# Three edits to the order of work in an RWKV loop: output products, evictions, and the bank pair of one column group

## The diff under test

Four places change. The third group (v1) goes to PSUM banks 2 and 3 instead of 4 and 5; the sums of the bonus of quarter 1, which use banks 2 and 3, then wait for its eviction, and the first scores, which use banks 5 and 6, wait only for the eviction of k1. In the slots of the loop proper VectorE evicts a finished group ahead of the side steps; in the preparation the order stays. On TensorE the output products of chunks 1 and 2 leave the first step: chunks 0 and 2 are issued behind the second step's state products, chunk 1 ahead of those of the third, behind the wait for the state.

```diff
@@ -374,7 +374,7 @@
 
     def side_pair(n):
 
-        return 2 if n in (0, 2) else 0
+        return {0: 2, 2: 1}.get(n, 0)
 
     LOOP_ROWS, GROUP_END = rows_by_slot()
     LAST_ROWS = GROUP_END[-1]
@@ -2256,10 +2256,12 @@
                 for n, s in LO_SLOT.items():
                     if s == now[0]:
                         lo(uc + n, n % 4)
+                if now[0] in GROUP_END and now[0] >= PRE:
+                    leave_loop(GROUP_END.index(now[0]))
                 for steps in side:
                     for _ in range(3 if now[0] < PRE else 2):
                         next(steps, None)
-                if now[0] in GROUP_END:
+                if now[0] in GROUP_END and now[0] < PRE:
                     leave_loop(GROUP_END.index(now[0]))
                 now[0] += 1
 
@@ -2911,6 +2913,7 @@
                 pe.wait_ge(S["bo_scaled"], 2 * q + 2)
                 if q:
                     pe.wait_ge(S["kk_max"], q + 1)
+                    pe.wait_ge(S["evicted"], gc + 3)
                 else:
                     pe.wait_ge(S["evicted"], g0 + 4)
                 for j in range(2):
@@ -3073,7 +3076,7 @@
                     if i:
                         pe.wait_ge(S[f"rw_end_{x}"], i)
                     elif x == 0:
-                        pe.wait_ge(S["evicted"], gc + 3)
+                        pe.wait_ge(S["evicted"], gc + 1)
                     if tt == 0:
                         pe.wait_ge(S["q_ready"], 3 * q + 3)
 
@@ -3159,9 +3162,10 @@
                         pe.wait_ge(*dve_at("mt", i))
                         by_head(t_b, rhs_part(1), AT_ST, 64)
                         by_head(tok(kv, 0), tok(kv, 1), AT_ST, 64)
-                        by_head(rhs_part(1), t_rbt, AT_Y, RC, chunks=(1, 2))
-                        by_head(tok(kv, 1), tile_of(RKT[x]), AT_Y, RC, chunks=(1, 2))
                     pe.wait_ge(S[f"rw_s_{x}"], 10 * (i // 3) + 1 + 3 * tt + c)
+                    if c == 2:
+                        by_head(rhs_part(1), t_rbt, AT_Y, RC, chunks=(1,))
+                        by_head(tok(kv, 1), tile_of(RKT[x]), AT_Y, RC, chunks=(1,))
                     for p in range(2):
                         for e in range(2):
                             at = AT_Y + RC * p
@@ -3176,8 +3180,8 @@
                                            stop=True, skip_group_check=True)
                     mm.then_inc(done, 1)
                     if c == 1:
-                        by_head(rhs_part(1), t_rbt, AT_Y, RC, chunks=(0,))
-                        by_head(tok(kv, 1), tile_of(RKT[x]), AT_Y, RC, chunks=(0,))
+                        by_head(rhs_part(1), t_rbt, AT_Y, RC, chunks=(0, 2))
+                        by_head(tok(kv, 1), tile_of(RKT[x]), AT_Y, RC, chunks=(0, 2))
 
             for _ in range(PRE):
                 fill()
```

## The program it belongs to

```python
def short_conv_group(zc, conv_w):
    gate_b, gate_c, hx = jnp.split(zc, 3, axis=-1)
    return gate_b * causal_dwconv_2(gate_c * hx, conv_w)
...
    def step(s, inp):
        r_t, w_t, k_t, v_t, a_t, b_t = inp
        sa = jnp.einsum('bhvk,bhk->bhv', s, a_t)
        s = s * w_t[:, :, None, :] + sa[..., None] * b_t[:, :, None, :] + v_t[..., None] * k_t[:, :, None, :]
        y_t = jnp.einsum('bhvk,bhk->bhv', s, r_t)
        return s, y_t
...
        n = rmsnorm(h, g_pre_mix)
        z = n @ w_in
        y_conv = short_conv_group(z[..., :CONV_COLS], conv_w)
        y_rwkv = rwkv7_group(z[..., CONV_COLS:], mu_rwkv, w_decay_up, w0, a_up, a0, g_up,
                             k_k, k_a, r_k, ln_x_w, ln_x_b)
        mix = jnp.concatenate([y_conv, y_rwkv], axis=-1) @ w_out
```

## Where the time went without the edit

| | |
|---|---|
| median of 3 runs | 2524.96 us (2523.26 to 2527.8) |
| the profiled execution | 2524.76 us, span 2522.9 us |
| TensorE matmul busy | 2477.2 us (98%), 25657 instructions |
| TensorE weight loads | 2383.9 us (94%) |
| VectorE busy | 1664.7 us (66%) |
| ScalarE busy | 1204.5 us (48%) |
| DMA | 420.56 MB, mean 167 GB/s |
| chain of waits | TensorE 93%, VectorE 4%, ScalarE 2% |
| loop with stages | from 1275.3 us, last stage's matmuls at about 1610 us |

### Its profile

The page is one execution under the profiler, slowest core; times in us unless marked ns, Lnnn a source line. Parts: engine busy times, 40 slices in busy tenths (PEclk is TensorE's granted clock), DMA queues, the critical chain, the costliest instruction groups (busy, mean ns, idle before and its releaser), DMA issues.

```text
span 2522.9 us, 60898 instructions
## 1 busy us (share of the span) xinstructions
PE 2477.2 (98%) x25657; PEld 2383.9 (94%) x25657; DVE 1664.7 (66%) x2172; ACT 1204.5 (48%) x1447; POOL 70.3 (3%) x74
## 2 busy tenths in 40 slices
PE   8999999999999999999999999999999999999998
PEld 7988999999999999999989899999999999999996
DVE  6776667666666666678765565566766655666666
ACT  5646545544445444455633323345544444444444
POOL 2000000000000000003100000001000000000000
PEclk9999999999999999999999999999999999999999
DMA  6555545655556556556543333345665565555653
GB/s 208 167 146 143 161 156 177 201 184 183 187 177 190 182 184 190 184 175 179 168 119 103 98 100 103 104 150 167 196 188 182 185 191 184 186 188 183 186 180 134
DMA packets 397820, 420.56 MB, mean 167 GB/s; under 512 B 15407, under 2 KB 372499, under 8 KB 397523
## 3 DMA queue, kind: packets, MB, share of 16 engines
q1 hardware_dynamic: 397170, 416.46, 54.0%
q10 hardware_dynamic: 496, 1.84, 0.3%
HBM read 416.14 MB, written 2.10 MB: 166 GB/s over the span
## 4 chain that ended last, share of the span: by engine, by line
PE 93%; DVE 4%; ACT 2%; issue 1%; SPq 0%; DMA 0%; DVEq 0%; ACTq 0%
PE psum L2496 25%; PE psum L2497 25%; PE psum L2498 25%; PE psum L2512 3%; PE psum L2510 3%; PE psum L2511 3%; PE psum L2943 2%; DVE w_lo L1326 1%; PE psum L3050 1%; ACT w_hi L716 1%; PE psum L3040 1%; PE psum L3168 0%; PE psum L3091 0%; PE psum L3174 0%; PE psum L2724 0%
## 5 line engine op out<-in xcount | busy, mean ns | idle before, releaser
L2496 PE MATMUL psum<-act_hi,w_hi 128*128 128x256 f32 (+3 forms) x4736 | 1353.5, 286 | 8.2 <-DVE act_lo L1364 5.1
L2497 PE MATMUL psum<-act_lo,w_hi 128*128 128x256 f32 (+3 forms) x4736 | 1334.1, 282 | 0.0
L2498 PE MATMUL psum<-act_hi,w_lo 128*128 128x256 f32 (+3 forms) x4736 | 1331.2, 281 | 0.0
L1326 DVE TENSOR_TENSOR w_lo<-raw,w_hi 128x1024 fp32r<-128x1024 f32 x788 | 966.7, 1237 | 496.2 <-ACT w_hi L716 495.9
L716 ACT ACTIVATE w_hi<-raw 128x1024 fp32r<-128x1024 f32 x788 | 830.0, 1057 | 921.6 <-PE psum L2498 789.4
L2496 PEld LDWEIGHTS psum<-act_hi,w_hi 128*128 128x128 f32 x4736 | 893.2, 189 | 18.3 <-DVE act_lo L1364 6.6
L2497 PEld LDWEIGHTS psum<-act_lo,w_hi 128*128 128x128 f32 x4736 | 893.3, 189 | 3.7 <-issue 2.1
L2498 PEld LDWEIGHTS psum<-act_hi,w_lo 128*128 128x128 f32 x4736 | 894.2, 189 | 0.0
L2496 PE MATMUL psum<-ff_hi,w_hi 128*128 128x256 f32 x640 | 181.3, 283 | 4.3 <-DVE up L1345 3.1
L2497 PE MATMUL psum<-ff_lo,w_hi 128*128 128x256 f32 x640 | 180.2, 281 | 0.0
L2498 PE MATMUL psum<-ff_hi,w_lo 128*128 128x256 f32 x640 | 180.1, 281 | 0.0
(11 more groups left out here) (420 smaller groups left out, 1918.8 us busy)
## 6 DMA issues: line engine op xcount, KB each, us to landing
raw<-in_w_in SPq DMA_DIRECT2D x188, 512.0 KB, 3.8
raw<-in_w_up SPq DMA_DIRECT2D x176, 512.0 KB, 3.6
raw<-in_w_down SPq DMA_DIRECT2D x176, 512.0 KB, 4.1
raw<-in_w_gate_up SPq DMA_DIRECT2D x176, 512.0 KB, 3.6
raw<-in_w_out SPq DMA_DIRECT2D x64, 512.0 KB, 3.5
x_rows<-in_x SPq DMA_DIRECT2D x8, 256.0 KB, 5.6
out_x<-out_rows SPq DMA_DIRECT2D x8, 256.0 KB, 2.2
raw<-in_w_in SPq DMA_DIRECT2D x4, 384.0 KB, 3.4
```

The source lines that it names most:

```text
L1326: dve.tensor_tensor(w_lo[:, slot], raw[:, slot], w_hi[:, slot].bitcast(F32), ALU.subtract).then_inc(S["lo_done"], 1)
L2496: pe.matmul(out_, wh, xh, start=first and r == 0, stop=False)
L2497: pe.matmul(out_, wh, xl, start=False, stop=False)
L2498: mm = pe.matmul(out_, wl, xh, start=False, stop=last and r == RK - 1)
```

## Forecast, written ahead of the run

TensorE was taken to set the pace in the RWKV loop, its matmuls 98% of the span. Terms -1.6 - 0.4 - 0.65 - 0.6 + 0.7 = -2.5 us gave 2522.4 us, range 2518.0 to 2526.5.

## On the chip

New time over old: 0.9965, so close to no change.

| | before | after |
|---|---|---|
| median | 2524.42 us | 2516.68 us |
| ratio, 95% interval | | 0.9965 (0.9954 to 0.9976) |
| the profiled execution, its span | 2524.76, 2522.9 us | 2517.21, 2515.4 us |

The kernel became faster by 0.35%, more than forecast. The median after takes in one execution of 4010.12 us, at a granted clock of 0.557, which the ratio leaves out; the median of the other five is 2516.16 us. TensorE's busy time is nearly the same (2477.2 and 2476.6 us). Of the 7.5 us that the span became shorter, 6.9 are time in which TensorE stood still: 45.7 us before, 38.8 after.

A forecast was written before the change was run, and what follows sets the result against it.

The forecast's parts named there:

- The failed step: Output products in the loop: only move between slots where projection matmuls already cover the wait for the state; given 0.
- The clock: Behind the gate_b wait, granted clock 0.94, about 1.7 us lost of 28; a shorter wait gives back 0.6 us.
- The eviction of b0: First gate_b wait in the loop: eviction put ahead of two VectorE side operations starts earlier, saving 1.6 us.
- Behind b1: The other of the loop's two waits for the eviction of gate_b: 0.4 us taken as saved.
- The first scores: TensorE's wait ahead of the first scores: they no longer wait for the v1 eviction, saving 0.65 us.
- The cost that was feared: Slot of c0: eviction first holds back two bonus scalings of 508 ns each, whose sums TensorE wants next; plus 0.7 us.

## Afterwards

### Why the prediction missed

The time fell from 2524.4 to 2516.7 us, below the range of 2518.0 to 2526.5, with 2522.4 as the likeliest. The main cause of what was left out: TensorE stood still for lack of instructions in the slots with the most small matmuls, and moving output products out of the first chunk step's slot saves it part of these stops. That move alone took the kernel from 2524.3 to 2521.2 us, 3.1 of the 7.7; evictions first, alone, gave 2.4, and the other bank pair, alone, 0.7.

- **The failed step: the moved output products were given 0,** because their number and form stay and the projection matmuls already cover the wait for the state. They were worth 3.1 us, and neither reason is what matters. TensorE stopped five times in the loop before, 0.9 to 1.7 us each, 7.0 in all, in the middle of small matmuls, waiting for no semaphore; each time it went on 1.2 to 1.4 us behind the end of a 16 KB instruction transfer. Three of the stops, 4.0 us, stood in the slot of a first step, which held the most small matmuls of both chains, 74 calls. With 16 of these calls in the slots of the second and third step, and nothing else changed, the stops there shrank to 0.8 us and all stops to 3.7. Issued in the same slot, but behind the state products, the 16 calls won nothing: 2524.5 us against 2524.3, with stops of 3.9 us there and 7.0 in all, though VectorE had the state 0.44 us sooner. So it is not an earlier state; it is the number of instructions in that slot, as far as these runs tell. Why three of the eleven such slots had a stop and the others none stays open.
- These stops were in the profile before: the waits of TensorE list 5.9 us as ended by "issue". The prediction counted only the lines that name another engine. The Trainium skill, in "Runtime: NRT & Kernel Launch", section "Instruction fetch mechanics", says that an engine's instructions are fetched in blocks of 16 KiB while it runs and that crossing a block is mostly hidden. The trace agrees as to the blocks and the "mostly": 62 transfers of 16 KB in 325 us of the loop, 57 of them without a stop of 0.4 us or more, five with one.
- **The clock was mis-sized.** The prediction took back 0.6 us at one place, behind the eviction of b0. There were two stretches at half clock in the loop, 3.4 us each, about 1.5 us of loss each by the pace of the large matmuls in them (0.23 us apiece against 0.125): one behind the eviction of b0, one behind a stop for instructions. Both went, each with its own cause: evictions first, alone, kept the clock whole behind b0; moved products, alone, kept it whole from 1400 to 1445 us; and neither did the other's. In "TensorE: Matmul & The Clock Gate", section "Terms", the Trainium skill puts the loss at the throttled time times the share of the clock that is missing; that is an estimate of 1.7 us for 3.4 us at half clock, near the 1.5 here.
- **The eviction of b0: the size was right.** 1.6 us were forecast for putting it ahead of the side steps; TensorE's gap went from 2.54 to 0.96 us. Behind b1 0.4 was forecast and a gap of 0.8, 0.5 of it idle, went. Evictions first, alone, made 2521.9 us against 2524.3.
- **The first scores were mis-sized by half.** The forecast took 0.65 us, about the eviction's own time. The eviction of v1 also stood behind VectorE's side steps for the next quarter, and TensorE's whole gap of 1.3 us, 1.0 of it idle, went. The other bank pair with its waits, alone, made 2523.6 us against 2524.3, which the noise does not tell from no change.
- **The cost that was feared did not come.** Held-back bonus scalings behind c0 were to cost 0.7 us. VectorE ended them at about 1374.5 us in the trace after, and TensorE began the sums at 1374.82, straight behind its small products: the slot's own work hid them.

### What to carry to other kernels

Where an unrolled stretch alternates dense runs of tiny matmuls with large ones, an instruction can be a cost of its own: count the instructions of each slot and level them, as one levels work. Read the lines of idle time that name no releaser, and lay them beside the instruction transfers before a move of work is priced at 0. And price a wait with what may follow it: in the kernel before, one gap of 2.5 us and one of 1.7 on TensorE each drew a loss of about 1.5 us at half clock behind it.

### What the runs showed of the hardware

By these runs TensorE can run dry of instructions in straight-line code with DMA engines only 37% busy (the loop before): 33 stops of 0.4 us or more in the loops of the six kernels ended 1.2 to 1.5 us behind the end of a 16 KB instruction transfer, the longest 1.77 us; one further gap of 0.41 us, in the kernel with the output products behind the state products, fits that less well: it ended 1.6 us behind one.

In the four kernels with a 2.54 us gap behind b0 (those without the earlier eviction) the granted clock fell to 0.5 for 3.4 us, from 0.1 us ahead of the gap's end in one of them to 1.1 us behind it in another; in the two with 0.96 us it stayed whole. Stops of 1.4 to 1.8 us were followed by half clock in some places and not in others, so the length of a stop alone did not decide.
